# Order of banks and k tiles in the matmul units of a two-layer decoder trunk

## The chip, the cores and the metric

The kernel runs on one core of a Trainium2 chip. The metric is the device time of one execution in microseconds (us); lower is better. TensorE is the matmul engine, VectorE (DVE), ScalarE (ACT) and GpSimd (POOL) are the other compute engines, SyncE (SP) issues transfers. Matmuls write to PSUM, in banks of 512 float32 a partition; all other data on the core lies in SBUF.

## What is computed

Two decoder layers over 256 tokens of width 2048, all in float32. Each layer projects its input by one wide matrix, runs four head groups (sparse attention with a learned index, two of differential attention, one of stick-breaking attention), projects the mix back, adds and normalizes, and then runs an MLP with a squared ReLU. Cut to what matters here:

```python
for l in range(DEPTH):
    m = hybrid_mixer(x, w_in[l], w_out[l], ...)     # h = x @ w_in, attention, mixed @ w_out
    x = layer_norm(ALPHA * x + m, ln1_g[l], ln1_b[l])
    hdn = jnp.square(jax.nn.relu(x @ w_up[l]))      # 2048 -> 8192
    x = layer_norm(ALPHA * x + hdn @ w_down[l], ln2_g[l], ln2_b[l])
```

## The kernel before

**Chunks, units, k tiles.** Every large product is cut into chunks of 512 columns of weights (the one of the index keys has 144). A chunk contracts over 2048 rows: 16 k tiles of 128 rows, taken as 8 units of PAIR = 2 k tiles. A layer has 17 projection chunks (one for the index keys, four for the index queries, and queries, keys and values of four head groups), 4 output chunks, and then four quarters of the MLP with 4 up chunks and 4 down chunks each.

**Two halves.** Each float32 value is split into a rounded part (hi) and a remainder (lo). ScalarE writes the hi weights of a unit (`split_hi`, L694), VectorE the lo weights (`split_lo`, L896), into a ring of four units. A unit's last matmul releases its place in the ring (`unit_free`).

**Feature chunks** (index queries, queries, keys, up): weights are the stationary operand, and the output is four tiles of 128 features by 256 tokens. Each tile has a PSUM bank of its own, so a feature chunk fills all four banks of `pw`. For each bank and k tile, a pair of matmuls: L459 streams hi and lo activations (512 columns) past the hi weights, L461 the hi activations (256 columns) past the lo weights, into the bank's second half. A unit is 4 banks x 2 k tiles x 2 matmuls.

**Token chunks** (values, output, down): activations are stationary, and the output is two tiles of 128 tokens by 512 features, in two banks; the next chunk's banks are chosen so that these two come last in its list (`BANKS`). For each bank and k tile three matmuls, L479 to L481. A unit is 2 banks x 2 k tiles x 3 matmuls.

**Order on TensorE.** TensorE runs its program in order: unit after unit, chunk after chunk, with the attention's small matmuls and transposes (into the other four banks, `pa`) between certain units. In unit 0 of a chunk it waits, before the first matmul into each bank, until that bank was emptied (`bank_free`). In unit 7 the last matmul into each bank signals that the bank is full (`bank_full`).

**Emptying the banks.** After an up chunk ScalarE copies the second half of each bank (`copy_halves`, L701), VectorE adds it to the first half (L918), which frees the bank, and then computes the squared ReLU of the same tile (L920), in this order for each of the four banks (`take_hidden`). Then VectorE computes the four remainders (L925), for which ScalarE rounds the tiles (L706), and then goes on with the lo weights of the next chunk's units 2, 3 and 4 (L896); those of units 0 and 1 were made before. After an index, query or key chunk it is the same copy, and one add for each bank (`add_halves`, L907). After a down or output chunk VectorE adds each bank to the running sum `y` (`add_to_y`, L933); where a LayerNorm follows, each add is followed by its statistics (L936). After a value chunk VectorE copies the banks (L912).

```python
for n, b in enumerate(BANKS[c]):                       # take_hidden
    dve.wait_ge(half_copied, ...)
    V.tensor_tensor(hidden[:, n, :], pw[:, b, 0:SEQ], half[:, n, :], ALU.add).then_inc(bank_free[b], 1)
    ...
    V.scalar_tensor_tensor(out=hidden[:, n, :], ..., op0=ALU.max, op1=ALU.mult).then_inc(hid_ready, 1)
```

Of the kernel before, what the change touches and what calls it, by code (L numbers as in the profile page):

```python
# [39 lines left out]
PAIR = 2  # L40
# [18 lines left out]
def build(nc, x, w_in, w_out, lam_vecs, a_norm_g, b_norm_g, c_norm_g, idx_k_norm_g, idx_k_norm_b,  # L59
# [12 lines left out]
    KT = D // P  # L72
    UNITS = KT // PAIR
    TT = SEQ // P
# [33 lines left out]
    BANKS, USES, used = [], [], [0] * HC  # L108
# [8 lines left out]
    U_Q = [USES[MLP0 + Q_CHUNKS][b] - USES[MLP0][b] for b in range(HC)]  # L117
    U_L = [USES[MLP0][b] + QUARTERS * U_Q[b] for b in range(HC)]
# [16 lines left out]
    with ExitStack() as ctx:  # L135
# [3 lines left out]
        def sem(name):  # L139
            return ctx.enter_context(nc.semaphore(name))  # L140
# [69 lines left out]
        bank_full = [sem(f"bank_full{b}") for b in range(HC)]  # L210
        bank_free = [sem(f"bank_free{b}") for b in range(HC)]
# [228 lines left out]
        def _(pe):  # L440
            now = Now()
# [5 lines left out]
            def feature_unit(c, u):  # L447

                slot = u % RING * PAIR

                pe.wait_ge(lo_ready, now.value((c + 1) * UNITS + u + 1, UNIT_L, UNIT_Q))
                for n, b in enumerate(BANKS[c]):
                    if u == 0:

                        pe.wait_ge(bank_free[b], now.value(USES[c][b] + 1, U_L[b], U_Q[b]))
                    for i in range(PAIR):
                        k = PAIR * u + i
                        cols = slice(n * P, (n + 1) * P)
                        nc.tensor.matmul(pw[:, b, :], w_hi[:, slot + i, cols], act_a[:, k].rearrange("p a t -> p (a t)"),  # L459
                                         start=(k == 0), stop=False)  # L460
                        last = nc.tensor.matmul(pw[:, b, SEQ:2 * SEQ], w_lo[:, slot + i, cols], act_a[:, k, 0, :],  # L461
                                                start=False, stop=(k == KT - 1))
                    if u == UNITS - 1:
                        last.then_inc(bank_full[b], 1)
                if u < UNITS - 1:
                    last.then_inc(unit_free, 1)

            def token_unit(c, u, src):

                slot, width = u % RING * PAIR, WIDTH[c]  # L470
                pe.wait_ge(lo_ready, now.value((c + 1) * UNITS + u + 1, UNIT_L, UNIT_Q))
                for t in range(TT):
                    b = BANKS[c][t]
                    if u == 0:
                        pe.wait_ge(bank_free[b], now.value(USES[c][b] + 1, U_L[b], U_Q[b]))
                    for i in range(PAIR):
                        k = PAIR * u + i
                        hi, lo = src[:, k, 0, t * P:(t + 1) * P], src[:, k, 1, t * P:(t + 1) * P]
                        nc.tensor.matmul(pw[:, b, 0:width], hi, w_hi[:, slot + i, 0:width], start=(k == 0), stop=False)  # L479
                        nc.tensor.matmul(pw[:, b, 0:width], hi, w_lo[:, slot + i, 0:width], start=False, stop=False)  # L480
                        last = nc.tensor.matmul(pw[:, b, 0:width], lo, w_hi[:, slot + i, 0:width],  # L481
                                                start=False, stop=(k == KT - 1))
                    if u == UNITS - 1:
                        last.then_inc(bank_full[b], 1)
                if u < UNITS - 1:
                    last.then_inc(unit_free, 1)

# [124 lines left out]
            with pe.Fori(0, DEPTH) as layer:  # L612
# [3 lines left out]
                for c in range(MLP0):  # L616
                    for u in range(UNITS):
                        if c == 0 and u % 2 == 0:

                            pe.wait_ge(a_ready, now.value(u + 2, T_L))  # L620
                        if c == OUT0 and u % 2 == 0:

                            pe.wait_ge(b_ready, now.value(u + 2, B_L))
                        if KIND[c] == "feature":
                            feature_unit(c, u)
                        else:
                            token_unit(c, u, act_a if c < OUT0 else act_b)
                        if c == 0 and u < 2:
                            turn_x(0, u + 2)
                        if (c, u) == (1, 4):  # L630
                            turn_k_idx()
                        if 2 <= c < 2 + IDX_CHUNKS and u == 1:
                            index_logits(c - 2)
                        for g in range(G):
                            v = FIRST + 3 * g + 2
                            kind = GROUPS[g][0]
                            if (c, u) == (v, 1):
                                scores(g)
                            if kind == "B" and (c, u) == (v, 6):
                                log_after()  # L640
                            if kind != "B" and (c, u) == (v + 1, 0):
                                turn_probs(g)
                            if (c, u) == (v + 1, 2):
                                attend(g)
                            if (c, u) == (v + 1, 4):
                                turn_rows(g)

                def mlp(first_quarter):
                    for j in range(Q_CHUNKS):
                        for u in range(UNITS):  # L650
                            if j < UPS:
                                if first_quarter and j == 0 and u % 2 == 0:

                                    pe.wait_ge(a_ready, now.value(H_T + u + 2, T_L))
                                feature_unit(MLP0 + j, u)
                                if first_quarter and j == 0 and u < 2:
                                    turn_x(1, u + 2)
                                continue
                            if j == UPS:

                                pe.wait_ge(b_ready, now.value(G * TT + PAIR * (u + 1), B_L, B_Q_))
                            token_unit(MLP0 + j, u, act_b)
# [650 lines left out]
```

## Time and profile before

| | |
|---|---|
| three runs | 2532.18, 2521.34, 2534.27 us (median 2532.18) |
| span of the profiled execution | 2523.2 us (the page gives no other time of it) |
| TensorE busy, matmuls / weight loads | 2467.2 us (98%) / 2108.6 us |
| VectorE, ScalarE, GpSimd busy | 1496.9, 1118.6, 68.6 us |
| mean granted TensorE clock | 0.990 of 2.4 GHz |
| transfers | 458.31 MB, 182 GB/s over the span |

The profiled execution is one execution of the same kernel, with the hardware profiler on; its span runs from the first to the last instruction. A duration of a matmul includes its way through the array, and matmuls overlap, so the pace of TensorE is read from the distance between starts. An idle time stands in brackets behind a row, with what ended it.

### The profile page before, as it was taken

How to read it: one execution, taken by the hardware profiler on the slowest of the kernel's cores; microseconds unless marked ns; L12 is line 12 of the kernel's file. 1: busy time of each engine (PE TensorE's matmuls, PEld its weight loads, DVE VectorE, ACT ScalarE, POOL GpSimd, SP SyncE). 2: the span in 40 equal slices, each digit the busy share in tenths (PEclk: the TensorE clock that was granted, in tenths of full speed). 3: DMA queues.
4: the chain of work that ended last, by engine and by line, in shares of the span. 5: the costliest groups of instructions: out<-in, count | busy, mean ns of one | idle time of the engine just before them, and what ended most of it. 6: DMA issues, size and time to landing. Idle time of an engine off the chain costs nothing.

```text
span 2523.2 us, 35620 instructions
## 1 busy us (share of the span) xinstructions
PE 2467.2 (98%) x12808; PEld 2108.6 (84%) x12808; DVE 1496.9 (59%) x1960; ACT 1118.6 (44%) x1493; POOL 68.6 (3%) x84
## 2 busy tenths in 40 slices
PE   7999999999999999999989999999999999999997
PEld 7888888878888888888788888888788888888886
DVE  5575666566556556556555756665665565565655
ACT  3444444444445344344334444443443453443443
POOL 2000000020000000000100000000200000000001
PEclk9999999999999999999979999999999999999999
DMA  7455555645655555655354555556456655656552
GB/s 267 163 186 168 172 172 171 207 167 194 198 186 185 198 177 192 199 184 193 111 167 160 191 168 168 167 167 217 170 181 200 190 192 187 194 188 199 186 193 91
DMA packets 229559, 458.31 MB, mean 182 GB/s; under 512 B 7280, under 2 KB 12144, under 8 KB 228240
## 3 DMA queue, kind: packets, MB, share of 16 engines
q1 hardware_dynamic: 225504, 441.74, 53.5%
q0 software_dynamic: 1616, 11.14, 1.2%
q10 hardware_dynamic: 2272, 3.15, 0.4%
q8 instruction: 112, 1.84, 0.3%
q14 instruction: 55, 0.45, 0.1%
HBM read 452.33 MB, written 3.67 MB: 181 GB/s over the span
## 4 chain that ended last, share of the span: by engine, by line
PE 95%; DVE 2%; DMA 1%; issue 1%; ACT 1%; POOL 0%; SPq 0%; DVEq 0%; ACTq 0%; POOLq 0%
PE pw L459 33%; PE pw L461 17%; PE pw L479 14%; PE pw L480 14%; PE pw L481 14%; PE pa L525 1%; DMA raw<-in_w_in_dram 1%; PE pa L601 1%; DVE y L976 1%; DVE w_lo L896 1%; PE pa L522 0%; PE pa L498 0%; DVE y L982 0%; PE pa L609 0%; DVE stats L936 0%
## 5 line engine op out<-in xcount | busy, mean ns | idle before, releaser
L896 DVE TENSOR_TENSOR w_lo<-raw,w_hi 128x1024 fp32r<-128x1024 f32 (+1 forms) x848 | 1021.5, 1219 | 759.9 <-ACT w_hi L694 748.7
L694 ACT ACTIVATE w_hi<-raw 128x1024 fp32r<-128x1024 f32 (+1 forms) x848 | 877.3, 1047 | 1070.4 <-PE pw L481 569.9
L459 PE MATMUL pw<-act_a,w_hi 128*128 128x512 f32 x3584 | 1267.8, 398 | 6.4 <-DVE w_lo L896 6.4
L461 PE MATMUL pw<-act_a,w_lo 128*128 128x256 f32 x3584 | 1005.0, 280 | 0.0
L459 PEld LDWEIGHTS pw<-act_a,w_hi 128*128 128x128 f32 x3584 | 674.0, 188 | 169.6 <-DVE w_lo L896 7.3
L461 PEld LDWEIGHTS pw<-act_a,w_lo 128*128 128x128 f32 x3584 | 677.8, 189 | 0.7
L479 PE MATMUL pw<-w_hi,act_b 128*128 128x512 f32 x1280 | 498.6, 390 | 0.2
L480 PE MATMUL pw<-w_lo,act_b 128*128 128x512 f32 x1280 | 498.0, 389 | 0.0
L481 PE MATMUL pw<-w_hi,act_b 128*128 128x512 f32 x1280 | 498.0, 389 | 0.0
L479 PEld LDWEIGHTS pw<-w_hi,act_b 128*128 128x128 f32 x1280 | 240.3, 188 | 51.0 <-issue 1.0
L481 PEld LDWEIGHTS pw<-w_hi,act_b 128*128 128x128 f32 x1280 | 240.3, 188 | 50.0
L480 PEld LDWEIGHTS pw<-w_lo,act_b 128*128 128x128 f32 x1280 | 240.3, 188 | 49.2
L701 ACT ACTIVATE half<-pw 128x256 f32<-128x256 f32 x224 | 86.0, 384 | 190.8 <-PE pw L461 190.8
L479 PE MATMUL pw<-w_hi,act_a 128*128 128x512 f32 (+1 forms) x320 | 124.9, 390 | 14.8 <-DVE w_lo L896 14.8
L480 PE MATMUL pw<-w_lo,act_a 128*128 128x512 f32 (+1 forms) x320 | 122.2, 382 | 0.0
L481 PE MATMUL pw<-w_hi,act_a 128*128 128x512 f32 (+1 forms) x320 | 122.2, 382 | 0.0
L933 DVE TENSOR_TENSOR y<-y,pw 128x512 f32<-128x512 f32 x80 | 54.3, 685 | 83.6 <-PE pw L481 83.6
L479 PEld LDWEIGHTS pw<-w_hi,act_a 128*128 128x128 f32 x320 | 65.4, 204 | 26.3 <-issue 13.2
L918 DVE TENSOR_TENSOR k_t<-pw,half 128x256 f32<-128x256 f32 x128 | 53.5, 418 | 51.7 <-ACT half L701 51.7
L418 POOL TENSOR_TENSOR y<-y,work 128x512 f32<-128x512 f32 x24 | 36.4, 1536 | 1571.9 <-DVE y L976 1571.9
L481 PEld LDWEIGHTS pw<-w_hi,act_a 128*128 128x128 f32 x320 | 65.3, 204 | 10.1
L480 PEld LDWEIGHTS pw<-w_lo,act_a 128*128 128x128 f32 x320 | 65.4, 204 | 10.0 <-issue 0.5
(129 smaller groups left out, 865.4 us busy)
## 6 DMA issues: line engine op xcount, KB each, us to landing
raw<-in_w_in_dram SPq DMA_DIRECT2D x128, 1024.0 KB, 5.1
raw<-in_w_up_dram SPq DMA_DIRECT2D x128, 1024.0 KB, 5.3
raw<-in_w_down_dram SPq DMA_DIRECT2D x128, 1024.0 KB, 5.2
raw<-in_w_out_dram SPq DMA_DIRECT2D x32, 1024.0 KB, 5.1
work<-in_ln_g_dram POOLq DMA_DIRECT2D x4, 1024.0 KB, 5.1
work<-in_ln_b_dram POOLq DMA_DIRECT2D x4, 1024.0 KB, 8.4
raw<-in_w_in_dram SPq DMA_DIRECT2D x8, 288.0 KB, 7.9
out_dram<-y SPq DMA_DIRECT2D x4, 512.0 KB, 2.8
```

The lines of the kernel that those rows point to most:

```text
L418: nc.gpsimd.tensor_tensor(y[:, t, cols], y[:, t, cols], ln_b[:, cols], ALU.add).then_inc(x_ready[t], 1)
L459: nc.tensor.matmul(pw[:, b, :], w_hi[:, slot + i, cols], act_a[:, k].rearrange("p a t -> p (a t)"), start=(k == 0), stop=False)
L461: last = nc.tensor.matmul(pw[:, b, SEQ:2 * SEQ], w_lo[:, slot + i, cols], act_a[:, k, 0, :], start=False, stop=(k == KT - 1))
L479: nc.tensor.matmul(pw[:, b, 0:width], hi, w_hi[:, slot + i, 0:width], start=(k == 0), stop=False)
L480: nc.tensor.matmul(pw[:, b, 0:width], hi, w_lo[:, slot + i, 0:width], start=False, stop=False)
L481: last = nc.tensor.matmul(pw[:, b, 0:width], lo, w_hi[:, slot + i, 0:width], start=False, stop=(k == KT - 1))
L525: last = nc.tensor.matmul(pa[:, 1 + h // 2, h % 2 * SEQ:(h % 2 + 1) * SEQ], q_t[:, h, P:SEQ], keys(h), start=True, stop=True)
L694: nc.scalar.activation(w_hi[:, slot:slot + PAIR, 0:width], raw[:, PAIR * u:PAIR * (u + 1), 0:width], ACT.Copy) \
L701: nc.scalar.activation(half[:, n, :], pw[:, b, SEQ:2 * SEQ], ACT.Copy).then_inc(half_copied, 1)
L896: V.tensor_tensor(w_lo[:, slot:slot + PAIR, 0:width], raw[:, PAIR * u:PAIR * (u + 1), 0:width], w_hi[:, slot:slot + PAIR, 0:width].bitcast ...
L918: V.tensor_tensor(hidden[:, n, :], pw[:, b, 0:SEQ], half[:, n, :], ALU.add).then_inc(bank_free[b], 1)
L933: V.tensor_tensor(piece, piece, pw[:, b, :], ALU.add).then_inc(bank_free[b], 1)
```

## The change

In both kinds of unit the two loops change places: the k tiles of the unit are the outer loop and the banks the inner one. The wait for a bank to be empty stands before the first k tile's matmul into that bank (`k == 0`), and the signal that a bank is full behind the last k tile's (`k == KT - 1`). No instruction is added or removed, and line numbers stay.

```diff
--- before.py
+++ after.py
@@ -449,19 +449,19 @@
                 slot = u % RING * PAIR
 
                 pe.wait_ge(lo_ready, now.value((c + 1) * UNITS + u + 1, UNIT_L, UNIT_Q))
-                for n, b in enumerate(BANKS[c]):
-                    if u == 0:
-
-                        pe.wait_ge(bank_free[b], now.value(USES[c][b] + 1, U_L[b], U_Q[b]))
-                    for i in range(PAIR):
-                        k = PAIR * u + i
+                for i in range(PAIR):
+                    k = PAIR * u + i
+                    for n, b in enumerate(BANKS[c]):
+                        if k == 0:
+
+                            pe.wait_ge(bank_free[b], now.value(USES[c][b] + 1, U_L[b], U_Q[b]))
                         cols = slice(n * P, (n + 1) * P)
                         nc.tensor.matmul(pw[:, b, :], w_hi[:, slot + i, cols], act_a[:, k].rearrange("p a t -> p (a t)"),
                                          start=(k == 0), stop=False)
                         last = nc.tensor.matmul(pw[:, b, SEQ:2 * SEQ], w_lo[:, slot + i, cols], act_a[:, k, 0, :],
                                                 start=False, stop=(k == KT - 1))
-                    if u == UNITS - 1:
-                        last.then_inc(bank_full[b], 1)
+                        if k == KT - 1:
+                            last.then_inc(bank_full[b], 1)
                 if u < UNITS - 1:
                     last.then_inc(unit_free, 1)
 
@@ -469,19 +469,19 @@
 
                 slot, width = u % RING * PAIR, WIDTH[c]
                 pe.wait_ge(lo_ready, now.value((c + 1) * UNITS + u + 1, UNIT_L, UNIT_Q))
-                for t in range(TT):
-                    b = BANKS[c][t]
-                    if u == 0:
-                        pe.wait_ge(bank_free[b], now.value(USES[c][b] + 1, U_L[b], U_Q[b]))
-                    for i in range(PAIR):
-                        k = PAIR * u + i
+                for i in range(PAIR):
+                    k = PAIR * u + i
+                    for t in range(TT):
+                        b = BANKS[c][t]
+                        if k == 0:
+                            pe.wait_ge(bank_free[b], now.value(USES[c][b] + 1, U_L[b], U_Q[b]))
                         hi, lo = src[:, k, 0, t * P:(t + 1) * P], src[:, k, 1, t * P:(t + 1) * P]
                         nc.tensor.matmul(pw[:, b, 0:width], hi, w_hi[:, slot + i, 0:width], start=(k == 0), stop=False)
                         nc.tensor.matmul(pw[:, b, 0:width], hi, w_lo[:, slot + i, 0:width], start=False, stop=False)
                         last = nc.tensor.matmul(pw[:, b, 0:width], lo, w_hi[:, slot + i, 0:width],
                                                 start=False, stop=(k == KT - 1))
-                    if u == UNITS - 1:
-                        last.then_inc(bank_full[b], 1)
+                        if k == KT - 1:
+                            last.then_inc(bank_full[b], 1)
                 if u < UNITS - 1:
                     last.then_inc(unit_free, 1)
```

## Rows read from the trace of the kernel before

**Rows 1.** the page's busy times, and its chain that ended last by engine
```profile
PE 2467.2 (98%) x12808; PEld 2108.6 (84%) x12808; DVE 1496.9 (59%) x1960; ACT 1118.6 (44%) x1493; POOL 68.6 (3%) x84
...
PE 95%; DVE 2%; DMA 1%; issue 1%; ACT 1%; POOL 0%; SPq 0%; DVEq 0%; ACTq 0%; POOLq 0%
```

**Rows 2.** the page's costliest groups: the first matmul of the feature pairs
```profile
L459 PE MATMUL pw<-act_a,w_hi 128*128 128x512 f32 x3584 | 1267.8, 398 | 6.4 <-DVE w_lo L896 6.4
```

**Rows 3.** timeline of TensorE, unit 7 of an up chunk: start us, us, instruction
```profile
601.41 0.40 PE L459 MATMUL pw<-act_a,w_hi 128*128 128x512 f32 x1
601.65 0.28 PE L461 MATMUL pw<-act_a,w_lo 128*128 128x256 f32 x1
601.77 0.40 PE L459 MATMUL pw<-act_a,w_hi 128*128 128x512 f32 x1
602.00 0.28 PE L461 MATMUL pw<-act_a,w_lo 128*128 128x256 f32 x1
602.12 0.40 PE L459 MATMUL pw<-act_a,w_hi 128*128 128x512 f32 x1
...
604.24 0.40 PE L459 MATMUL pw<-act_a,w_hi 128*128 128x512 f32 x1
```

**Rows 4.** timeline of TensorE, inside a token unit
```profile
1002.11 0.39 PE L480 MATMUL pw<-w_lo,act_b 128*128 128x512 f32 x1
1002.34 0.39 PE L481 MATMUL pw<-w_hi,act_b 128*128 128x512 f32 x1
1002.57 0.39 PE L479 MATMUL pw<-w_hi,act_b 128*128 128x512 f32 x1
```

**Rows 5.** timeline of ScalarE at the end of that up chunk
```profile
602.32 0.38 ACT L701 ACTIVATE half<-pw 128x256 f32<-128x256 f32 x1 [2.47 <-PE pw L461]
```

**Rows 6.** timeline of VectorE at the end of that up chunk
```profile
602.74 0.42 DVE L918 TENSOR_TENSOR k_t<-pw,half 128x256 f32<-128x256 f32 x1 [1.63 <-ACT half L701]
...
603.54 0.42 DVE L918 TENSOR_TENSOR k_t<-pw,half 128x256 f32<-128x256 f32 x1
...
605.12 0.41 DVE L918 TENSOR_TENSOR k_t<-pw,half 128x256 f32<-128x256 f32 x1
...
605.91 1.42 DVE L925 TENSOR_TENSOR act_b<-k_t,act_b 128x256 fp32r<-128x256 f32 x4
607.43 3.50 DVE L896 TENSOR_TENSOR w_lo<-raw,w_hi 128x1024 fp32r<-128x1024 f32 x3
```

**Rows 7.** timeline of VectorE and TensorE around a wait
```profile
35.27 3.93 DVE L896 TENSOR_TENSOR w_lo<-raw,w_hi 128x1024 fp32r<-128x1024 f32 x1 [2.53 <-ACT w_hi L694]
...
39.26 0.50 PE L459 MATMUL pw<-act_a,w_hi 128*128 128x512 f32 x1 [2.06 <-DVE w_lo L896]
39.60 0.28 PE L461 MATMUL pw<-act_a,w_lo 128*128 128x256 f32 x1
```

**Rows 8.** timeline of VectorE and TensorE, ends of two down chunks
```profile
1068.92 1.27 DVE L933 TENSOR_TENSOR y<-y,pw 128x512 f32<-128x512 f32 x2
...
1069.20 0.39 PE L459 MATMUL pw<-act_a,w_hi 128*128 128x512 f32 x1
...
2502.57 0.69 DVE L936 BATCH_NORM_STATS2 stats<-y 128x6 f32<-128x512 f32 x1
2503.21 0.69 DVE L933 TENSOR_TENSOR y<-y,pw 128x512 f32<-128x512 f32 x1
```

**Rows 9.** timeline of ScalarE, rounding of weights in two feature chunks
```profile
598.79 1.06 ACT L694 ACTIVATE w_hi<-raw 128x1024 fp32r<-128x1024 f32 x1 [1.77 <-PE pw L461]
...
2184.64 1.06 ACT L694 ACTIVATE w_hi<-raw 128x1024 fp32r<-128x1024 f32 x1 [1.71 <-PE pw L461]
```

**Rows 10.** stretches: length, busy by engine, PEclk (granted clock), DMA share, GB/s
```profile
516.60:531.50 14.90, 10.88 (x73) 9.32 (x72) 11.13 (x21) 6.62 (x11) 4.50 (x4) 0.94 0.23 70
529.70:533.10 3.40, 3.18 (x13) 2.59 (x13) 3.31 (x5) 2.64 (x5) 2.67 (x3) 0.50 0.00 0
36.00:42.00 6.00, 3.94 (x23) 3.22 (x22) 6.00 (x4) 2.60 (x5) 2.14 (x1) 1.00 0.80 271
```

## The prediction

> **What bounds the kernel now.** I read the page's busy times first, then the chain that ended last, to see which engine a lost microsecond must come out of. TensorE is busy 98% of the 2523.2 us span and is 95% of the chain [rows 1]: every wait put in front of a matmul is paid in full, and nothing that other engines save is seen. The costliest groups are the feature pairs, 3584 of them [rows 2].
>
> Next I read TensorE's timeline inside a unit, looking at start to start, since the durations overlap. In a feature unit the steps are 0.24 us (L459 to L461) and 0.12 us (L461 to the next L459). The step from 601.65 to 601.77 stays in a bank; the one from 602.00 to 602.12 goes to the next bank. Both are 0.12 [rows 3]. In a token unit 1002.11 to 1002.34 stays in a bank and 1002.34 to 1002.57 changes it: 0.23 both [rows 4]. So the trace already holds both kinds of step, and they cost the same.
>
> Last I read the stretch where a chunk ends and the next begins, on ScalarE and VectorE, because the change moves the moment at which a bank is finished [rows 5, 6].
>
> **Part 1: different banks for consecutive pairs.** Instruction count, operands and loads stay as they are. Of eight steps between feature pairs four stay in a bank today, none after; the two matmuls within a pair still share one. By rows 3 and 4 each step gains nothing. Bounds: no gain, up to all that a pair takes above its neighbour of the other rhythm (below). I take 0.
>
> **Part 2: banks finish later in the last unit.** This is the cost. Today a feature chunk's unit 7 finishes bank 0 after 2 of its 8 pairs, then one bank every 2 pairs. After the change all four finish in the second half: bank n after pair 5+n. At the other end, unit 0 of the next chunk asks for its four banks over 4 pairs in place of 8. The same four banks serve consecutive feature chunks, so the time for emptying them shrinks at both ends.
>
> Worked in us from the start of unit 7 (601.41), at 0.353 a pair (2.83 a unit, 601.41 to 604.24) [rows 3]:
> - Bank n's last L461 starts at (4+n) x 0.353 + 0.235. ScalarE's copy starts 0.32 after that start (602.00 to 602.32) [rows 3, 5]. Copy 0 starts at 1.97; today 0.91.
> - VectorE's add starts 0.42 after the copy (602.32 to 602.74) [rows 5, 6]: 2.39.
> - In the MLP, VectorE follows each add with the squared ReLU of the same bank, so its adds stand 0.79 apart (602.74, 603.54, 605.12 for the first, second and fourth). Already today this chain, not the copy, sets their pace [rows 6]. Last add: 2.39 + 2.38 = 4.77; with its 0.41 it ends at 5.18.
> - TensorE's restart: where it had waited for VectorE, VectorE ended at 39.20, the next matmul began at 39.26, and its L461 came 0.34 later in place of 0.23 [rows 7]: 0.06 + 0.11 = 0.17.
> - Bank 3's first pair thus starts at 5.35 and ends at 5.71. Without waits 12 pairs end at 4.24. **Lost: 1.47 us.** Waits at banks 0 to 2 are inside that.
>
> Today bank 3's add ends at 605.53 and the bank is asked for 6 pairs after 604.24, at 606.36: 0.83 of slack, so nothing is lost now.
>
> Such boundaries (up chunk to up chunk) are 3 a quarter, 4 quarters, 2 layers: 24 x 1.47 = **35.3 us**.
>
> What is queued behind: VectorE's three products for units 2 to 4 of the next chunk, today from 607.43 (6.02) and 3.50 long [rows 6], start as much later as the last add does, 4.77 against 3.71, and are all done at 10.6. Unit 2 asks for the first of them at 3 x 2.83 + 1.47 = 9.96, unit 3 for the second at 12.8. Weights stay covered. Unit-release signals and weight transfers keep their places: a unit's last matmul is its last in either order.
>
> The other boundaries:
> - Up chunk to down chunk, 8 times: bank 0 waits to 2.39 + 0.42 + 0.17 = 2.98 against 2.83, 0.15. Bank 1 is free at 3.77, asked for at 2.98 + 3 x 0.227 = 3.66: 0.11 more. 8 x 0.26 = 2.1.
> - Projection chunks (feature to feature 16 times, key to value 8 times): no ReLU between adds, VectorE can issue such work every 0.33 us (4 in 1.42) [rows 6], so the adds follow the copies at 0.353 and only bank 0's 0.15 is lost. 24 x 0.15 = 3.6.
> - Down chunk to the next quarter's first up chunk, 6 times: the second add ends at 1070.19 [rows 8], plus 0.17 is 1070.36. That bank is asked for 3 pairs after 1069.20, at 1070.26: 6 x 0.1 = 0.6.
> - The four LayerNorm ends, a serial stretch: token tile 0 finishes 3 matmuls later, 0.68; its add, its statistics and the other tile's add, which starts 0.64 after the statistics start [rows 8], follow at once, so the norm starts 0.68 later. 4 x 0.68 = 2.7.
>
> **Sum:** 35.3 + 2.1 + 3.6 + 0.6 + 2.7 = 44.3 us. Against the profiled span, 2523.2, that is 2567.5. The page gives the span alone; the three runs are 2521.34 to 2534.27, their median 9.0 above the span. I add the sum to the median: **2576 us**, 1.7% more.
>
> **A cost that the trace leaves open.** Feature units come in two rhythms at the same full clock: 2.83 us (1.06 + 1.77 around 598.79) and 2.77 (1.06 + 1.71 around 2184.64) [rows 9]. By counting such rows, 38 of the 56 feature chunks end in the slower, 18 in the faster. Wherever other matmuls or a wait stood between two units, the rhythm could change. All fast: 38 x 8 x 0.054 = 16.4 us less; all slow: 18 x 8 x 0.054 = 7.8 more. Nothing says which, so I take 0 and keep both ends.
>
> **The rivals.**
> A. *Faster.* Place: the steps between pairs. Mechanism: adding to a bank just written holds a matmul up, and switching frees it. It wins over part 2 only if 3584 feature pairs and the 1600 token groups of three gain more than 44.3 / 5184 = 8.5 ns each. At twice that, 17 ns, the time is 2532 + 44 - 88 = 2488. Against: rows 3 and 4, where both kinds of step are equal to their last digit. 0.05.
> B. *No change that can be measured.* The banks come free in time, or the change's pairs are not what sets the last bank. That needs under 0.3 us a boundary in the MLP in place of 1.47; about 2540. Against: the chain of adds is in program order on VectorE and already runs without gaps. 0.07.
> C. *The clock falls too.* At a LayerNorm, in a stretch in which TensorE was busy for 10.88 of 14.90 us, the granted clock fell to 0.50 (1.2 GHz), where it stayed from 529.7 to 533.1 [rows 10]. If each of the 24 boundaries brought such a stretch, each would cost up to half of its 3.4 us, 41 us: 2617. Against: after a single idle time of 2.06 us [rows 7] the clock stayed at 1.00 (2.4 GHz) over 36 to 42 [rows 10]; here the waits at a boundary are four and shorter. 0.06. The Trainium skill, "TensorE: Matmul & The Clock Gate", section "A second HAM failure mode: psum-queue depth-cycling", speaks for it: a kernel that cycled through PSUM banks each iteration idled a little between its groups of matmuls, and its clock went up and down. No row here shows that within a chunk.
>
> **How the numbers follow.** The forecast has 0.82. Its own range: 2576 with the rhythm's ends, 2560 to 2584. The runs shown spread by 11 us below the median, which takes the low end to 2550; the restart, if nothing or twice what I took, moves the sum by 6 us, and some boundaries with a fallen clock take the high end to 2600. About what a measurement can tell from no change is 0.5%, 12.7 us: faster A, 0.05; same B, 0.07; slower the forecast and C, 0.88.
>
> **What the changed profile would show.** Right: the adds of L918 start about 1.06 us later in unit 7, still 0.79 apart; TensorE has new waits on VectorE's add, three or four a boundary, some 35 us in all in the MLP and under 5 in the projections; pair steps stay at 0.35. Wrong: no waits of TensorE on these adds (B), feature units under 2.77 us in mid-chunk (A), granted clock below 1.00 behind boundaries (C), or waits at other lines.

## The result, and the profile after

| | before | after |
|---|---|---|
| median of the runs compared (lowest to highest) | 2526.76 us (2521.0 to 2534.27, 4 runs) | 2571.09 us (2568.64 to 2572.98, 4 runs) |
| ratio, with its 95% interval | | 1.0178 [1.0159, 1.0197] |
| span of the profiled execution | 2523.2 us | 2571.2 us |

The change makes the kernel 44.3 us slower. The measured median is inside the range, and the sum of the prediction was 44.3 us too; that the two agree to the tenth is chance, as the kernel before alone spreads over 13 us and the spans of the two profiled executions differ by 48.05. The forecast of 2576 lies 5 us above the measured median because the three runs of before that it started from had a median of 2532.18, and the four compared here have 2526.76. The profiled execution of after took 2572.86 us, 1.7 more than its span.

The page of after, busy times and chain:

```profile
PE 2499.1 (97%) x12808; PEld 2110.2 (82%) x12808; DVE 1492.1 (58%) x1960; ACT 1119.4 (44%) x1493; POOL 69.0 (3%) x84
...
PE 92%; DVE 4%; issue 2%; ACT 1%; DMA 0%; POOL 0%; DVEq 0%; SPq 0%; ACTq 0%; POOLq 0%
PE pw L459 32%; PE pw L461 16%; PE pw L479 14%; PE pw L480 14%; PE pw L481 14%; DVE k_t L918 2%; PE pa L525 1%; PE pa L601 1%; DVE y L976 1%; DVE w_lo L896 1%; PE pa L522 0%; DMA raw<-in_w_in_dram 0%; PE pa L498 0%; ACT half L701 0%; DVE y L982 0%
```

Against [rows 1], work on VectorE has doubled its share of the chain, from 2% to 4%, and the adds of the up chunks (L918) alone are 2% of it, though VectorE is no busier than before. The waits of TensorE, its weight loads (PEld) and its matmuls (PE) each with a view of their own (us in total, times, longest us):

```profile
PEld pw L459 <- DVE k_t L918: 40.5, 96, 0.5
...
PE pw L459 <- DVE k_t L918: 12.8, 72, 0.2
```

96 is 24 boundaries x 4 banks: every bank of every boundary between up chunks is waited for, and L918 is the instruction that frees it. [Rows 2] had no such releaser. The two totals overlap, since a matmul waits while its weights do, so neither is the loss. The matmuls' own 72 are three a boundary: at the first bank only the weight load shows the wait. What a boundary costs is read from starts. TensorE in after, across the end of an up chunk (unit 7 starts at 611.89, the next chunk's unit 0 at 614.75):

```profile
611.89 0.40 PE L459 MATMUL pw<-act_a,w_hi 128*128 128x512 f32 x1
...
614.75 0.49 PE L459 MATMUL pw<-act_a,w_hi 128*128 128x512 f32 x1
615.08 0.28 PE L461 MATMUL pw<-act_a,w_lo 128*128 128x256 f32 x1
615.54 0.50 PE L459 MATMUL pw<-act_a,w_hi 128*128 128x512 f32 x1 [0.18 <-DVE k_t L918]
615.88 0.28 PE L461 MATMUL pw<-act_a,w_lo 128*128 128x256 f32 x1
616.34 0.50 PE L459 MATMUL pw<-act_a,w_hi 128*128 128x512 f32 x1 [0.17 <-DVE k_t L918]
616.67 0.28 PE L461 MATMUL pw<-act_a,w_lo 128*128 128x256 f32 x1
617.13 0.50 PE L459 MATMUL pw<-act_a,w_hi 128*128 128x512 f32 x1 [0.18 <-DVE k_t L918]
617.46 0.28 PE L461 MATMUL pw<-act_a,w_lo 128*128 128x256 f32 x1
617.58 0.40 PE L459 MATMUL pw<-act_a,w_hi 128*128 128x512 f32 x1
...
618.99 0.40 PE L459 MATMUL pw<-act_a,w_hi 128*128 128x512 f32 x1
```

The first four pairs of the new chunk stand 0.79 apart in place of 0.35, and in the brackets of the last three stands L918. Unit 0 takes 4.24 us (614.75 to 618.99) where an undisturbed one takes 2.83 [rows 3]. VectorE over the same time:

```profile
614.27 0.42 DVE L918 TENSOR_TENSOR k_t<-pw,half 128x256 f32<-128x256 f32 x1 [2.69 <-ACT half L701]
614.73 0.42 DVE L920 SCALAR_TENSOR_TENSOR k_t<-k_t 128x256 f32<-128x256 f32 x1
615.07 0.42 DVE L918 TENSOR_TENSOR k_t<-pw,half 128x256 f32<-128x256 f32 x1
...
615.86 0.42 DVE L918 TENSOR_TENSOR k_t<-pw,half 128x256 f32<-128x256 f32 x1
...
616.66 0.42 DVE L918 TENSOR_TENSOR k_t<-pw,half 128x256 f32<-128x256 f32 x1
```

The adds start 2.38 us after unit 7 does, and 0.79 apart, as each is followed by its squared ReLU. Before, the first stood at 1.33 (602.74 less 601.41) [rows 3, 6]. Each of TensorE's first four pairs starts 0.47 to 0.48 after the start of its add (614.27 to 614.75, 615.07 to 615.54). So TensorE, the bound, now runs at VectorE's pace for four pairs of each boundary. The clock plays no part at these boundaries, as the stretches of unit 7 and of unit 0 show (length, then busy of PE, PEld, DVE, ACT and POOL, PEclk, DMA share, GB/s):

```profile
611.89:614.75 2.86, 2.86 (x19) 2.34 (x17) 0.45 (x2) 0.90 (x3) 0.00 (x0) 1.00 0.54 158
614.75:618.99 4.24, 3.71 (x18) 2.52 (x17) 4.05 (x12) 3.11 (x8) 0.00 (x0) 1.00 0.36 141
```

**Where the 48.05 us between the two spans are.** For each boundary I took the time from the start of a chunk's unit 7 to the start of the next chunk's unit 1 in both traces, and for the rest unit 1 to unit 7; the differences:

| place | times | predicted us | after less before, us |
|---|---|---|---|
| up to up | 24 | 35.3 | 35.14 (1.46 each, 1.40 to 1.57) |
| up to down | 8 | 2.1 | 1.99 |
| projections, to a feature chunk or to values | 24 | 3.6 | 3.66 |
| down to up, next quarter | 6 | 0.6 | -0.03 |
| LayerNorm ends | 4 | 2.7 | 3.27 |
| inside feature chunks (mostly the rhythm) | | 0 (-16.4 to +7.8) | -3.53 |
| inside token chunks, token to token | | 0 | 0.06 |
| start, and index keys to the first index queries | | none | +7.34 |

These make 47.9, and the terms that the prediction named make 44.03 of it. Of the -3.53, -1.62 are the first index query chunk, where before had the wait of [rows 7] and after has none; the rhythm is the other -1.9.

The LayerNorm row is not all of the predicted kind. At the two of these ends that an up chunk follows, 1.05 and 1.13 here, the granted clock was 0.50 for 6.8 us in after, where it was for 3.4 in before ([rows 10] has one of the two). The same columns, for the inner part of these stretches:

```profile
534.60:541.30 6.70, 5.37 (x19) 4.28 (x20) 5.92 (x8) 4.46 (x7) 5.97 (x5) 0.50 0.00 0
1814.60:1821.30 6.70, 5.73 (x21) 4.54 (x22) 5.92 (x8) 4.49 (x7) 5.96 (x5) 0.50 0.00 0
```

The longer stretch does not need the new order: with the old one in a token chunk's last unit it came at 8 of 16 such ends (before and the runs below), with the new one at 9 of 10; whether the order makes it likelier is open. With the old order these ends came within 0.25 of before where the half clock lasted 3.4 us, and 0.44 to 0.95 longer where it lasted 6.8 (1.06 and 1.22 where it fell once more behind). So a large part of 1.05 and 1.13 goes with the clock. The other two ends, 0.44 and 0.65, came out at 0.43 to 0.65 in each kernel with the new order in a token chunk's last unit, and within 0.18 of nothing in the others.

The last row is no part of the mechanism: its second part, 5.91, was 3.1, 3.7 and 0.0 in e2_first, e11_fours and e1_last, whatever their order, and is told of at the end.

### The profile page after: what moved, and what is told of

Same layout as the page of the kernel before. It is cut to its first block, busy times and chain, and to the rows that moved or that the text cites. A ratio compares the mean times of both kernels' runs of the same rounds, so it can differ in the third digit from the quotient of the medians.

```text
span 2571.2 us, 35620 instructions
## 1 busy us (share of the span) xinstructions
PE 2499.1 (97%) x12808; PEld 2110.2 (82%) x12808; DVE 1492.1 (58%) x1960; ACT 1119.4 (44%) x1493; POOL 69.0 (3%) x84
## 4 chain that ended last, share of the span: by engine, by line
PE 92%; DVE 4%; issue 2%; ACT 1%; DMA 0%; POOL 0%; DVEq 0%; SPq 0%; ACTq 0%; POOLq 0%
PE pw L459 32%; PE pw L461 16%; PE pw L479 14%; PE pw L480 14%; PE pw L481 14%; DVE k_t L918 2%; PE pa L525 1%; PE pa L601 1%; DVE y L976 1%; DVE w_lo L896 1%; PE pa L522 0%; DMA raw<-in_w_in_dram 0%; PE pa L498 0%; ACT half L701 0%; DVE y L982 0%
## 5 line engine op out<-in xcount | busy, mean ns | idle before, releaser
L694 ACT ACTIVATE w_hi<-raw 128x1024 fp32r<-128x1024 f32 (+1 forms) x848 | 876.3, 1046 | 1082.1 <-PE pw L481 565.6
L459 PE MATMUL pw<-act_a,w_hi 128*128 128x512 f32 x3584 | 1285.8, 402 | 20.8 <-DVE k_t L918 12.8
L461 PE MATMUL pw<-act_a,w_lo 128*128 128x256 f32 x3584 | 1005.5, 281 | 0.0
L459 PEld LDWEIGHTS pw<-act_a,w_hi 128*128 128x128 f32 x3584 | 675.5, 188 | 209.3 <-DVE k_t L918 40.5
L461 PEld LDWEIGHTS pw<-act_a,w_lo 128*128 128x128 f32 x3584 | 679.3, 190 | 0.7
L701 ACT ACTIVATE half<-pw 128x256 f32<-128x256 f32 x224 | 80.3, 384 | 195.5 <-PE pw L461 195.5
L918 DVE TENSOR_TENSOR k_t<-pw,half 128x256 f32<-128x256 f32 x128 | 53.7, 419 | 85.0 <-ACT half L701 85.0
```

Source lines behind the costliest of these rows:

```text
L694: nc.scalar.activation(w_hi[:, slot:slot + PAIR, 0:width], raw[:, PAIR * u:PAIR * (u + 1), 0:width], ACT.Copy) \
L701: nc.scalar.activation(half[:, n, :], pw[:, b, SEQ:2 * SEQ], ACT.Copy).then_inc(half_copied, 1)
```

## The experiments

The theory: the banks are finished later in unit 7 and asked for earlier in unit 0, VectorE's chain of adds is what empties them, and switching banks is worth nothing. Rivals: the new order costs something of its own between pairs; switching banks gains something that the boundaries hide; the waits pull the clock down. Below, "the kernel after" means the new order in all units. Each run was timed against the kernel before on the same chip.

**e1_last: the old order in unit 7 alone.** A list says in which units the bank is the outer loop.

```diff
+FEATURE_BANK_OUTER = (7,)
+TOKEN_BANK_OUTER = (7,)
+            def steps_of(count, bank_outer, u):
+                if u in bank_outer:
+                    return [(i, n) for n in range(count) for i in range(PAIR)]
+                return [(i, n) for i in range(PAIR) for n in range(count)]
...
-                for i in range(PAIR):
+                for i, n in steps_of(HC, FEATURE_BANK_OUTER, u):
...
-                for i in range(PAIR):
+                for i, t in steps_of(TT, TOKEN_BANK_OUTER, u):
```

> New order everywhere except unit 7 of each chunk, which goes bank by bank as before. Theory (the time to empty the banks): banks are finished at the old times, so the up chunk's adds start 1.33 us into unit 7, 0.79 apart, and bank n is ready for TensorE at 1.92 + 0.79 n; unit 0 asks at 2.83 + 0.353 n, so only bank 3 is late, 4.30 against 3.89: 0.41 us a boundary in place of 1.47. 24 x 0.41 = 9.8; projections, whose adds follow the copies 0.71 apart, bank 3 at 4.04 against 3.89, 16 x 0.15 = 2.4; LayerNorm ends and value or down boundaries about 0. Sum +12 us over the kernel before, about 2539. Rival 1 (the cost lies in the order inside every unit, each change of bank costs): 7 of 8 units keep it, +39 us, about 2566. Rival 2 (switching banks gains, and the gain is hidden behind the waits): under 2527.

Measured: 2534.21 us, ratio 1.0033 [1.0021, 1.0044], so +8.3 us. The 24 boundaries cost 0.413 each (9.9 us), the projections 2.5, token chunks nothing; inside the feature chunks 1.8 us came back, 3.5 by their rhythm less 1.7 for a wait near the start. In the waits, one bank of each boundary is left, the last asked for (here and in the next runs line numbers stand 5 or 6 higher: L465 is L459, L923 is L918):

```profile
PEld pw L465 <- DVE k_t L923: 11.5, 24, 0.5
```

**e2_first: the old order in unit 0 alone.** The lists are all that differs from e1_last, and so in the three runs told of with lists only.

```diff
+FEATURE_BANK_OUTER = (0,)
+TOKEN_BANK_OUTER = (0,)
```

> New order everywhere except unit 0 of each chunk, which goes bank by bank as before. Theory: banks are finished late (adds from 2.39 us, 0.79 apart, bank n ready for TensorE at 2.98 + 0.79 n) but asked for at the old times, 2.83 + 0.707 n; with the first wait bank 3 is late by 5.35 against 4.95: 0.40 us a boundary of up chunks, 24 x 0.40 = 9.6; projections 24 x 0.15 = 3.6; up to down 8 x 0.15 = 1.2; LayerNorm ends 2.7. Sum +17 us, about 2544. So undoing either end alone gives back most of the 44 us, since the emptying has 0.8 us of slack in the old order and each end takes about 1.1 from it. Rival 1 (cost in every unit): +39 us, about 2566. A rival in which only the late finish counts (the waits come from unit 7): +44 unchanged, about 2571.

Measured: 2542.41 us, ratio 1.0066 [1.0041, 1.0092], so +16.5 us. Boundaries 0.413 each, up to down 0.12, projections 0.15. Either half of the change alone costs 0.41 a boundary, and both together 1.46: each takes three pairs, 1.06, out of the same slack of 0.83, and only what exceeds it is paid, with the restart's 0.17 on top: 1.06 - 0.83 + 0.17 = 0.40 for one, 2.12 - 0.83 + 0.17 = 1.46 for both.

**e3_both: the old order in units 0 and 7, the new one in units 1 to 6.** Here three quarters of all pairs switch banks at each step, with no boundary moved.

```diff
+FEATURE_BANK_OUTER = (0, 7)
+TOKEN_BANK_OUTER = (0, 7)
```

> New order in units 1 to 6, bank by bank in units 0 and 7. This keeps the change of banks in 6 of 8 units and takes both ends of the emptying back to the old times. Theory: same time as before, within what the two rhythms of feature units allow, 2527 with -16 to +8 us; no wait of TensorE on the adds of L918 or L907. Rival 1 (each change of bank costs): 6 of 8 units, +33 us, about 2560. Rival 2 (changing banks gains something that the waits hid): clearly under 2521, outside the runs of before, with pairs under 0.34 us in mid-chunk.

Measured: 2523.86 us, ratio 0.9994 [0.9982, 1.0006]. No wait on the adds is left, and the boundaries between up chunks are as before (-0.01 us each on the mean). Pairs that go to different banks run like pairs that stay: what the change was about has no effect here, either way. ScalarE's rounding, which follows the units, shows their pace inside a chunk with the new order:

```profile
592.02 1.06 ACT L699 ACTIVATE w_hi<-raw 128x1024 fp32r<-128x1024 f32 x1 [1.76 <-PE pw L467]
594.85 1.06 ACT L699 ACTIVATE w_hi<-raw 128x1024 fp32r<-128x1024 f32 x1 [1.77 <-PE pw L467]
```

2.83 us a unit, the slower of the two rhythms of [rows 9], to the digit.

**e4_adds: the kernel after, but VectorE makes the four adds first and then the four squared ReLUs.** This takes VectorE's other work out of the chain and leaves TensorE's order alone.

```diff
                     V.tensor_tensor(hidden[:, n, :], pw[:, b, 0:SEQ], half[:, n, :], ALU.add).then_inc(bank_free[b], 1)
+                for n, b in enumerate(BANKS[c]):
                     dve.wait_ge(bank_free[b], now.value(USES[c][b] + 2, U_L[b], U_Q[b]))
```

> The changed kernel, but after an up chunk VectorE makes its four adds first and the four squared ReLUs behind them; nothing else differs. Theory: the squared ReLU between two adds is what sets 0.79 us a bank; without it the adds follow the copies 0.353 apart, as they do in the projections, and a boundary of up chunks loses 0.15 us in place of 1.47. 24 x 0.15 = 3.6, projections 3.6, up to down 8 x 0.15 = 1.2, LayerNorm ends 2.7: +11 us over before, about 2538. Rival 1 (cost in every unit) and a rival in which TensorE waits for ScalarE's copies and not for the adds: unchanged, about 2571. Rival 2 (a hidden gain of the order): under 2527.

Measured: 2531.82 us, ratio 1.003 [1.0014, 1.0045]. Up-to-up boundaries cost 0.116 in place of 1.46, like those of the projections, which never had a ReLU between the adds:

```profile
PEld pw L465 <- DVE k_t L923: 4.9, 24, 0.2
```

So 32 of the 35 us hang on the squared ReLUs that stood between the adds. The run is 6 us below the expected time; in its trace units 1 to 7 of the feature chunks, mostly the rhythm again, are 4.6 us shorter than before's.

**e6_old_adds: adds first with the old order**, so that the gain of e4 is not one that the kernel before would have had as well.

> The kernel before (bank by bank everywhere), with the four adds first and the four squared ReLUs behind them. Theory: the emptying has 0.8 us of slack there, so making it shorter changes nothing: 2526, within the rhythms' -16 to +8 us, no wait of TensorE on the adds. If the squared ReLU between the adds cost anything of its own (on ScalarE, or in the units behind), it would show here as a gain like that of the changed kernel with the adds first, some 33 us, 2493.

Measured: 2526.88 us, ratio 1.0011 [1.0, 1.0023]; the boundaries between up chunks moved by 0.01 us on the mean. With 0.83 us of slack, the order on VectorE is free.

**e5_token and e7_feature: the new order in token chunks alone, and in feature chunks alone.**

In e5_token (e7_feature has the two lists the other way round):

```diff
+FEATURE_BANK_OUTER = (0, 1, 2, 3, 4, 5, 6, 7)
+TOKEN_BANK_OUTER = ()
```

> New order in token chunks only; feature chunks go bank by bank in all units, as before. Theory: no feature boundary loses anything; only the four LayerNorm ends, where token tile 0 is finished 3 matmuls later, cost 0.68 us each: +2.7 us, about 2528.5, and in the trace the four stretches behind a LayerNorm 0.6 to 0.7 us longer, the token units unchanged at 2.72. Rival 1 (each change of bank costs): token units make up 400 of 848 units, so about half of the 44 us, 2548.

> New order in feature chunks only; token chunks go bank by bank. Theory: up boundaries 24 x 1.47 = 35.3, up to down 8 x 0.15 = 1.2 (the second bank is asked for 6 matmuls later, at 4.34, and is free at 3.77), projections 3.6, LayerNorm ends 0: +40 us, about 2566. Rival 1 (each change of bank costs): a little over half of the 44 us, about 2550.

Measured: e5_token 2526.63 us, ratio 1.0016 [1.0002, 1.003], the LayerNorm ends 0.43 to 0.97 longer and the boundaries between up chunks unchanged; e7_feature 2566.49 us, ratio 1.0171 [1.0148, 1.0193], the boundaries 1.464 each again. Within the intervals the two halves add up to the whole: 1.71% in the feature chunks, 0.16% in the token chunks, 1.78% together.

**e8_double: the kernel after with one more VectorE instruction behind each squared ReLU.** It works on a tile that isn't used then; the adds move from 0.79 to 1.13 apart. This lengthens the suspected wait, and asks the clock's rival (C) what a longer wait does.

```diff
+                    V.scalar_tensor_tensor(out=q_t[:, n, :], in0=q_t[:, n, :], scalar=0.0, in1=q_t[:, n, :],
+                                           op0=ALU.min, op1=ALU.subtract)
```

> The changed kernel with one more VectorE instruction of the squared ReLU's size behind each squared ReLU, on a tile that nothing reads at that time. Theory: it adds about 0.34 us to the distance of the adds, 1.14 in place of 0.79, so bank 3's add moves by 3 x 0.34: 2.50 us a boundary in place of 1.47, 24 x 1.03 = 24.8 more; up to down 8 x 0.34 = 2.7 more. About 2571 + 27 = 2598. Rivals in which VectorE's distance between the adds is not what TensorE waits for (the order itself, ScalarE's copies, weights): unchanged, about 2571.

Measured: 2615.84 us, ratio 1.0363 [1.0341, 1.0385], 44.7 us above the kernel after where 27 were expected. (That is between the medians; with each against its own kernel before it is 47.7, and between the spans of the two profiled executions 43.0.) 17 of the 24 boundaries cost 0.97 to 1.08 more, as expected. The other 7 cost 1.89 to 2.38 more. The stretch behind one of these (columns as in the stretches above):

```profile
618.60:622.00 3.40, 3.40 (x12) 2.87 (x11) 3.40 (x7) 2.98 (x4) 0.00 (x0) 0.50 0.00 0
```

and TensorE up to it and in it:

```profile
616.92 0.50 PE L459 MATMUL pw<-act_a,w_hi 128*128 128x512 f32 x1 [0.51 <-DVE k_t L918]
617.26 0.28 PE L461 MATMUL pw<-act_a,w_lo 128*128 128x256 f32 x1
618.05 0.50 PE L459 MATMUL pw<-act_a,w_hi 128*128 128x512 f32 x1 [0.51 <-DVE k_t L918]
...
619.07 0.63 PE L459 MATMUL pw<-act_a,w_hi 128*128 128x512 f32 x1
619.49 0.41 PE L461 MATMUL pw<-act_a,w_lo 128*128 128x256 f32 x1
619.71 0.63 PE L459 MATMUL pw<-act_a,w_hi 128*128 128x512 f32 x1
```

Behind three waits with 0.51 or 0.52 us of idle each, the granted clock fell to 0.50 (1.2 GHz) for 3.40 us, in which pairs start 0.64 apart (619.07 to 619.71) in place of 0.35. The seven falls make about 11 us (7 x 1.0 more at the boundary, and 0.5 in the unit behind). Another 6 us are the first down chunk of each of the eight quarters, 0.70 to 0.81 longer inside. TensorE's weight loads there wait for remainders of weights, which VectorE makes behind the longer chain of the last up chunk; the kernel after has 3.1 us in this row:

```profile
PEld pw L479 <- DVE w_lo L896: 9.4, 9, 2.2
```

The expected 24.8 and 2.7, the 11 and the 6 make 44.5. With the kernel after, at 0.18 of idle a wait, no boundary inside the MLP showed a fallen clock.

**e9_grouped: the old order of banks, two long matmuls and then two short ones.** This came from the two rhythms: does the alternation of 512 and 256 columns have to do with them?

```diff
-                    for i in range(PAIR):
+                    for i, low in ((0, False), (1, False), (0, True), (1, True)):
...
+                        if not low:
+                            last = nc.tensor.matmul(pw[:, b, :], w_hi[:, slot + i, cols], act_a[:, k].rearrange("p a t -> p (a t)"),
...
+                        else:
+                            last = nc.tensor.matmul(pw[:, b, SEQ:2 * SEQ], w_lo[:, slot + i, cols], act_a[:, k, 0, :],
...
```

> What the order of matmuls can do to the two rhythms of feature units (2.77 and 2.83 us). The kernel before, bank by bank, but within a bank the two 512-column matmuls of the unit come first and the two 256-column ones behind them, in place of 512, 256, 512, 256. If the slower rhythm comes from a weight load that does not quite fit under a 256-column matmul, the number of those steps stays, and both rhythms stay: 2525 with -16 to +8 us. If it comes from the alternation of long and short, all units take one rhythm: about 2510 were it the fast one (2.773 us in every undisturbed feature unit), about 2533 were it the slow one. Two short ones in a row could also add up to a third, slower rhythm, above 2.83 us a unit.

Measured: 2515.33 us, ratio 0.9973 [0.9957, 0.9988]: 0.27% below the kernel before, and the fastest version here. There is one rhythm, as expected if the alternation matters, but neither of the two known ones: it is a third one between them (line numbers 2 higher, L696 is L694):

```profile
592.90 1.06 ACT L696 ACTIVATE w_hi<-raw 128x1024 fp32r<-128x1024 f32 x1 [1.73 <-PE pw L463]
595.68 1.06 ACT L696 ACTIVATE w_hi<-raw 128x1024 fp32r<-128x1024 f32 x1 [1.73 <-PE pw L463]
```

Of the steps between the starts of units 1 to 6 in the 56 feature chunks (280), those that nothing delayed (under 2.86) are 2.79 in 221 of 222 cases here; before, 65 were 2.77 and 157 were 2.82 or 2.83.

**e11_fours and e10_eights: four long and four short in a row, and eight and eight,** in units 1 to 6; units 0 and 7 as in e9_grouped. Here with eight; the other has a 2 for the 4.

```diff
+                per = 1 if u in (0, UNITS - 1) else 4
+                for n0 in range(0, HC, per):
+                    for low in (False, True):
+                        for n in range(n0, n0 + per):
...
+                            for i in range(PAIR):
```

> As above, with four 512-column matmuls and then four 256-column ones in units 1 to 6. If the number of changes between long and short counts, it lies between the kernels with two and with eight in a row: 2510 to 2515 in the first case, above 2515 in the second.

> As the kernel with two long and two short matmuls in a row, but units 1 to 6 of a feature chunk issue all eight 512-column matmuls first and then all eight 256-column ones (units 0 and 7 keep the order of two and two, so no boundary moves). If it is the alternation of long and short that makes the pairs slow, fewer changes bring the units of the middle from 2.787 us to 2.77 or below: 56 chunks x 6 units x 0.015 = 5 us less, about 2510. If a short matmul in front of another short one costs more (its weight load is as long as the short matmul's step), units 1 to 6 get longer than 2.79, and the time is above 2515.

Measured: e11_fours 2523.37 us, ratio 1.0 [0.9987, 1.0014], units of 2.81; e10_eights 2521.95 us, ratio 0.9986 [0.997, 1.0002], units of 2.79. Both times lie above 2515, as the second case of each expectation had it, but four were to lie between two and eight and do not: two in a row give 2.787, four 2.806, eight 2.793 on the mean. So neither the number of changes between long and short nor the length of a row of short ones orders them.

## Why the prediction was right

**What bounds the kernel**: TensorE's chain. Right: the waits and delays put in front of matmuls, 44.03 us in the two traces, stand beside 44.3 us between the medians; no part was hidden. The near equality of these two numbers is in part luck, since 1 to 2 of the 44.03 (an estimate: twice the 0.44 to 0.95 above) go with the longer half clock behind the LayerNorms, and the medians hold a rhythm and a start of their own.

**Part 1, bank switching at 0**: right, and shown by e3_both, where the switching is there in units 1 to 6 and the boundaries are not moved: 0.9994 [0.9982, 1.0006]. Rival A needed 8.5 ns a group, which on the steps of six units of eight would have been 33 us.

**Part 2, up to up, 1.47 each**: measured 1.46, and each step of the working is in the trace: first add at 2.38 from the start of unit 7 (2.39), adds 0.79 apart (0.79), the second to fourth bank's pairs 0.18 behind an idle engine, an L461 0.33 behind its L459 (0.34). That it needs the order on VectorE and both ends on TensorE was argued in the prediction and is shown by e4_adds, e1_last and e2_first: 0.12, 0.41 and 0.41 in place of 1.46. Rival B, the banks free in time, needed under 0.3.

**The small terms**: up to down 1.99 for 2.1, projections 3.66 for 3.6. Down to up was 0.6 predicted and none found in sum: three of the six ends grew by 0.08 to 0.10, as predicted, and the other three shrank by 0.08 to 0.14, since before already had a delay there (in its trace these three unit 0s take 2.88 to 2.92, the others 2.81). The LayerNorm ends came to 3.27 for 2.7, but not by the predicted mechanism alone: two of them came to 0.44 and 0.65 for 0.68 each, and at the other two the half clock lasted twice as long as before, which the prediction did not have. How much of these two is the order is open.

**The rhythm**: 0 was taken between -16.4 and +7.8; about -1.9 came. That the units could change their rhythm was right (96 of 223 undisturbed steps were 2.77 after, 65 of 222 before). That it is the waits that throw them over is not shown: e3_both and e6_old_adds, without waits on the adds, have 88 and 80 such steps. It stays unpredictable, and it is part of why e1_last, e4_adds and others came out a few microseconds below what was expected of them.

**Rival C, the clock**: no boundary of the 24 lost it here. With longer waits it came: e8_double made them 0.33 longer, and 7 of 24 boundaries lost the clock. The Trainium skill, "TensorE: Matmul & The Clock Gate", section "A second HAM failure mode: psum-queue depth-cycling", tells of a kernel that idled a little between groups of matmuls in cycled banks and whose clock went up and down. By that rule the kernel after could have lost the clock too; its trace does not show it at 0.18 us of idle a wait, and that of e8_double does at 0.51.

**What was not foreseen**: the longer half clock behind two LayerNorms, and the 7.3 us at the start of the profiled execution (5.7 with the -1.62 of the first index query chunk), a placing of GpSimd's work that other runs show weaker or not at all.

## What to carry to other kernels

A loop order inside an accumulation is decided at its two ends: with banks inside, the time from a bank's last pair to the next chunk's first pair into it falls from six pairs (2.12 us) to three (1.06), and the banks are asked for every 0.35 us, while the emptying chain takes 0.79 a bank; with banks outside, it overlaps for nothing here. Look at what the emptying engine does between two releases: here the squared ReLUs between the adds were 32 of 35 us, and putting all releases first (e4_adds) gave these back. If a new order is wanted in the middle, keep the old one in the first and last unit (e3_both).

## What the runs showed of the hardware

**Pairs have more than one steady pace.** At the same full clock a unit of 8 long and 8 short matmuls takes 2.77 or 2.83 us when they alternate, 2.79 when they come two and two, 2.81 in fours and 2.79 in eights. What sets these is open; it is worth 0.27% here.

**Idle times and the clock.** Three waits with 0.18 us of TensorE idle each, 0.79 apart: clock 1.00 at all 24 boundaries. Three of 0.51, 1.13 apart: 0.50 for 3.40 us behind 7 of 24. A single idle time went both ways: 2.06 us left the clock at 1.00 in before [rows 7, 10], and 2.14 us in e3_both, behind a LayerNorm, ended in a stretch at 0.50:

```profile
1804.27 0.76 PE L465 MATMUL pw<-act_a,w_hi 128*128 128x512 f32 x1 [2.14 <-DVE w_lo L901]
...
1804.30:1807.70 3.40, 3.40 (x11) 2.92 (x12) 3.32 (x3) 0.00 (x0) 0.03 (x1) 0.50 0.85 340
```

What decides between them no run here shows.

**VectorE beside GpSimd.** In the profiled execution of after, GpSimd's start-up work fell on VectorE's first two full remainders of weights. GpSimd at that time, and in before beside the remainder of [rows 7] (the last line):

```profile
29.77 1.94 POOL L395 TENSOR_SCALAR_AFFINE_SELECT bias<-bias 128x2048 f32<-128x2048 f32 x1 [5.46 <-DMA bias<-skew]
31.81 4.45 POOL L406 TENSOR_SCALAR y<-y 128x4096 f32<-128x4096 f32 x1
...
34.49 3.65 POOL L406 TENSOR_SCALAR y<-y 128x4096 f32<-128x4096 f32 x1
```

VectorE beside it in after:

```profile
30.15 2.64 DVE L896 TENSOR_TENSOR w_lo<-raw,w_hi 128x1024 fp32r<-128x1024 f32 x1 [1.50 <-ACT w_hi L694]
32.71 4.62 DVE L896 TENSOR_TENSOR w_lo<-raw,w_hi 128x1024 fp32r<-128x1024 f32 x1
37.25 0.29 DVE L1002 COPY ikw<-pw 128x144 f32<-128x144 f32 x1
```

and the stretch of TensorE behind it (columns as in the stretches above):

```profile
36.20:43.00 6.80, 5.40 (x17) 4.63 (x18) 4.71 (x10) 1.15 (x2) 0.06 (x1) 0.50 0.65 204
```

The two remainders took 7.18 us together, where three take 3.50 elsewhere [rows 6]; [rows 7] has one of 3.93. Each of the three ended 1.06 to 1.08 us after GpSimd's instruction did (32.79 and 31.71, 37.33 and 36.26, 39.20 and 38.14), close to the 1.2 that one takes undisturbed, as if it had waited for GpSimd to end. The copies that free the index keys' banks came behind them at 37.25, TensorE stood idle for 3.72 us, and the granted clock was 0.50 over the 6.80 us that the last fence shows. Spans of GpSimd are rough, and that the one engine waits for the other was not tried by an experiment of its own.
